# Row norms and expert sums shared with ScalarE and TensorE in a two-layer MoE transformer, with constant matmuls in the router's waits

### What does this kernel compute?

```python
y = jnp.concatenate([mix, mem_out], axis=-1) @ p['w_o']
x = _layer_norm(DEEPNORM_ALPHA * x + y, p['ln_g'][0], p['ln_b'][0])
f = _moe_ffn(x, router_w, router_bias, p['moe_w_in'], p['moe_w_out'])
x = _layer_norm(DEEPNORM_ALPHA * x + f, p['ln_g'][1], p['ln_b'][1])

def _layer_norm(x, g, b):
    xf = x.astype(F32)
    mu = jnp.mean(xf, axis=-1, keepdims=True)
    var = jnp.mean(jnp.square(xf - mu), axis=-1, keepdims=True)
    y = (xf - mu) * lax.rsqrt(var + LN_EPS) * g.astype(F32) + b.astype(F32)
    return y.astype(x.dtype)
```

### What was edited?

- The mean and the sum of squared deviations of row tiles 2 and 3 in the first norm of each layer, and of all four in the second, are computed by ScalarE (one Copy and one Square, each with an accumulated sum) in place of VectorE's batch-norm statistics. VectorE divides by D and adds the epsilon.
- In the second norm the sum of a row tile and its two scaled expert outputs is made by TensorE in PSUM for tiles 1 and 2 of layer 0 and tiles 1, 2 and 3 of layer 1. It takes float32 matmuls of 512 columns: two with the identity, four with a diagonal matrix of the gates, which ScalarE builds during the experts.
- VectorE's order of steps follows. Tile 3 of layer 0 is added right after the scaled row of tile 1.
- TensorE does 15 matmuls of constants per layer (`keep_busy`) into PSUM bank 7: three ahead of the transpose of row tile 3, five behind the logits, two behind the positions, two and three behind the first two token tables.
- Between the layers TensorE's sums stand behind the keys, the transposes of rows among and behind the values.

The diff, without the declarations of semaphores and of the tiles of gates and without the changed waits of GpSimd:

```diff
@@ constants @@
+PE_ROWS = ((1, 2), (1, 2, 3))
+SUM_BANKS = ((2, 6), (0, 2, 4))
...
@@ -591,10 +614,27 @@
                     act.wait_ge(*step_used(layer, st - 2))
                 a.copy(out_h[st % 2], wo_raw(layer, st)).then_inc(wo_h_a, 1)
 
-            def x_high(layer):
-                for t in range(TT):
-                    if layer == 1:
-                        kv_out(4 + t)
+            def row_stats(i, t, rows, scratch):
+
+                if i:
+                    act.wait_ge(var_a, i)
+                a.activation(scratch, rows, ACT.Copy, scale=-1.0 / D, accum_out=mv[:, t, 0:1]).then_inc(mean_a, 1)
+                act.wait_ge(mean_a, i + 1)
+                a.activation(scratch, rows, ACT.Square, bias=mv[:, t, 0:1], accum_out=mv[:, t, 1:2]).then_inc(var_a, 1)
+
+            def added_stats(layer, t):
+                if t in PE_ROWS[layer]:
+                    act.wait_ge(sum_mm, added_by_pe(layer, t))
+                else:
+                    act.wait_ge(yg_v, by_dve(layer, t))
+                row_stats(layer * 6 + 2 + t, t, added(layer, t), wh_f[:, 0:D])
+
+            def residual_stats(layer, t):
+                act.wait_ge(op_v, 2 * t + 2 + layer * 2 * TT)
+                row_stats(layer * 6 + t - 2, t, xrow[:, t, :], arena[:, 4096:4096 + D])
+
+            def x_high(layer, tiles=range(TT)):
+                for t in tiles:
                     for b in range(2):
                         act.wait_ge(tp_mm, 2 * layer * 2 * TT + 2 * t + b + 1)
                         a.copy(xh[:, 4 * b:4 * b + 4, t * P:(t + 1) * P],
@@ -736,6 +776,10 @@
                 rows_high(1, 1)
                 step(0, 0)
                 step(1, 1)
+                act.wait_ge(gates_v, layer + 1)
+                for n, t in enumerate(PE_ROWS[layer]):
+                    for kk in range(2):
+                        a.activation(gate_turn[2 * n + kk], ident[:, :], ACT.Copy, scale=near_gate[:, kk, t:t + 1]).then_inc(turn_a, 1)
                 with act.Fori(0, (E - 4) // 2) as i:
                     step(0, 2 * i + 2)
                     step(1, 2 * i + 3)
@@ -826,7 +872,16 @@
                 moe(layer)
                 if layer == 0:
                     memory_of_layer_1()
-                    x_high(1)
+                    kv_out(4)
+                    kv_out(5)
+                for t in range(TT):
+                    if layer == 0 and t == TT - 1:
+                        kv_out(6)
+                        x_high(1, (0,))
+                    added_stats(layer, t)
+                if layer == 0:
+                    kv_out(7)
+                    x_high(1, (1, 2, 3))
 
 
         @block.vector
@@ -988,6 +1043,21 @@
                     dve.wait_ge(ln_in, 32 * (i + 1))
                 own.mark(v_.scalar_tensor_tensor(out=xrow[:, t, :], in0=xrow[:, t, :], scalar=mv[:, t, 0:1], in1=lnp[:, 0, :],
                                                  op0=ALU.subtract, op1=ALU.mult))
+                dve.wait_ge(ln_rs, i * TT + t + 1)
+                own.wait()
+                v_.scalar_tensor_tensor(out=xrow[:, t, :], in0=xrow[:, t, :], scalar=rstd[:, t:t + 1], in1=lnp[:, 1, :],
+                                        op0=ALU.mult, op1=ALU.add).then_inc(row_ready, 1)
+
+            def norm_scaled(t, rows):
+                v_.scalar_tensor_tensor(out=xrow[:, t, :], in0=rows, scalar=mv[:, t, 0:1], in1=lnp[:, 0, :],
+                                        op0=ALU.add, op1=ALU.mult).then_inc(v_order, 1)
+                own.n = own.n + 1
+
+            def norm_variance(s, t):
+                dve.wait_ge(var_a, s + 1)
+                v_.tensor_scalar(mv[:, t, 1:2], mv[:, t, 1:2], 1.0 / D, LN_EPS, ALU.mult, ALU.add).then_inc(ln_var, 1)
+
+            def norm_last(i, t):
                 dve.wait_ge(ln_rs, i * TT + t + 1)
                 own.wait()
                 v_.scalar_tensor_tensor(out=xrow[:, t, :], in0=xrow[:, t, :], scalar=rstd[:, t:t + 1], in1=lnp[:, 1, :],
@@ -1033,10 +1103,13 @@
                 xT_half(layer, 1)
                 wo_low(layer, first + 8)
                 wo_low(layer, first + 9)
-                for t in range(2, TT):
-                    add(t)
-                    norm_head(2 * layer, t)
-                    norm_mid(2 * layer, t)
+                add(2)
+                add(3)
+                for t in (2, 3):
+                    norm_variance(layer * 6 + t - 2, t)
+                    norm_scaled(t, xrow[:, t, :])
+                norm_last(2 * layer, 2)
+                norm_last(2 * layer, 3)
                 xT_half(layer, TT - 2)
                 xT_half(layer, TT - 1)
 
@@ -1231,16 +1305,38 @@
 
             def combine(layer):
                 i = 2 * layer + 1
-                for t in range(TT):
+                own.wait()
+                dve.nop().then_inc(x_final, 1)
+
+                def add_outputs(t):
                     for k in range(2):
                         dve.wait_ge(yg_in[2 * t + k], 16 * (layer + 1))
                         v_.scalar_tensor_tensor(out=xrow[:, t, :], in0=yg[:, 2 * t + k, :], scalar=near_gate[:, k, t:t + 1],
                                                 in1=xrow[:, t, :], op0=ALU.mult, op1=ALU.add).then_inc(yg_v, 1)
-                        dve.wait_ge(yg_v, 2 * t + k + 1 + layer * 2 * TT)
-                    norm_head(i, t)
-                    norm_mid(i, t)
-                    if layer == 0 and t >= 2:
-                        x_low(1, t - 2)
+                        dve.wait_ge(yg_v, by_dve(layer, t) - 1 + k)
+
+                def scaled(t):
+                    s = layer * 6 + 2 + t
+                    if t == 0:
+                        dve.wait_ge(ln_in, 32 * (i + 1))
+                    norm_variance(s, t)
+                    norm_scaled(t, added(layer, t))
+
+                add_outputs(0)
+                scaled(0)
+                scaled(1)
+                norm_last(i, 0)
+                if layer == 0:
+                    add_outputs(3)
+                scaled(2)
+                norm_last(i, 1)
+                if layer == 0:
+                    x_low(1, 0)
+                scaled(3)
+                norm_last(i, 2)
+                norm_last(i, 3)
+                if layer == 0:
+                    x_low(1, 1)
 
             def conv_taps(ct, first, last):
 
@@ -1567,17 +1663,32 @@
                     if st in (TURN_AFTER, TURN_AFTER + 1):
                         x_transpose(2 * layer + 1, st - TURN_AFTER)
 
+            def keep_busy(n):
+
+                for _ in range(n):
+                    t_.matmul(ps[:, 7, :].rearrange("p (a n) -> p a n", a=4), ident[:, :], ones[:, :].unsqueeze(1).to_broadcast([P, 4, P]),
+                              start=True, stop=True)
+
             def route(layer):
                 pe.wait_ge(op_v, layer * 2 * TT + 5)
-                for t in range(TT):
-                    if t >= 2:
-                        x_transpose(2 * layer + 1, t)
+
+                def logits(t):
                     pe.wait_ge(xT_a, layer * TT + t + 1)
                     pe.wait_ge(xT_v, layer * TT + t + 1)
                     for k in range(KD):
                         ins = t_.matmul(ps[:, 4, t * E:(t + 1) * E], xT[:, k, t * P:(t + 1) * P], rw[:, k, :],
                                         start=(k == 0), stop=(k == KD - 1))
-                ins.then_inc(rt_mm, 1)
+                    return ins
+
+                logits(0)
+                logits(1)
+                x_transpose(2 * layer + 1, 2)
+                pe.wait_ge(op_v, layer * 2 * TT + 8)
+                keep_busy(3)
+                x_transpose(2 * layer + 1, 3)
+                logits(2)
+                logits(3).then_inc(rt_mm, 1)
+                keep_busy(5)
                 pe.wait_ge(pick_v, 1 + layer)
 
                 t_.matmul(ps[:, 5, 0:(TT + 1) * E], before[:, :], both[:, :, :], start=True, stop=False, skip_group_check=True)
@@ -1585,6 +1696,7 @@
                     ins = t_.matmul(ps[:, 5, (u + 1) * E:(TT + 1) * E], ones_b[:, :], both[:, u, :].unsqueeze(1).to_broadcast([P, TT - u, E]),
                                     start=False, stop=True, skip_group_check=True)
                 ins.then_inc(pos_mm, 1)
+                keep_busy(2)
 
             def token_sums(where, group):
 
@@ -1768,6 +1882,22 @@
                     t_.matmul(ps[:, 3, :], ones[:, :], gl[:, ct % 2, :], start=(ct == 0), stop=(ct == KD - 1)).then_inc(var_mm, 1)
                 pe.wait_ge(var_v, 1)
 
+            def add_outputs(layer):
+
+                pe.wait_ge(x_final, layer + 1)
+                pe.wait_ge(y_a, E + layer * E)
+                for n, t in enumerate(PE_ROWS[layer]):
+                    pe.wait_ge(turn_a, 2 * (len(PE_ROWS[0]) * layer + n) + 2)
+                    for half in range(2):
+                        cols = slice(half * 512, half * 512 + 512)
+                        t_.matmul(ps[:, SUM_BANKS[layer][n] + half, :], ident[:, :], xrow[:, t, cols], start=True, stop=False)
+                    for k in range(2):
```

(43 more changed lines are left out.)

### What did one profiled run look like?

The page is one execution under the profiler, slowest core; times in us unless marked ns, Lnnn a source line. Parts: engine busy times, 40 slices in busy tenths (PEclk is TensorE's granted clock), DMA queues, the critical chain, the costliest instruction groups (busy, mean ns, idle before and its releaser), DMA issues.

```text
span 1462.5 us, 16286 instructions
## 1 busy us (share of the span) xinstructions
PE 1263.9 (86%) x5785; PEld 1000.8 (68%) x5785; DVE 992.5 (68%) x1036; ACT 746.1 (51%) x893; POOL 107.6 (7%) x153
## 2 busy tenths in 40 slices
PE   8999998798387999999849999999847799999970
PEld 7878776476366888888647778757645688888850
DVE  2234243466568888888484887867666888888857
ACT  3133233341245777777425565736223577777740
POOL 0001001101200000000030000000020000000003
PEclk9999998999589999999989999999957899999995
DMA  8421110001667999999941211000066799999934
GB/s 300 134 77 58 59 68 30 0 0 34 253 229 278 388 411 395 409 410 375 313 157 35 81 58 58 29 29 0 1 244 244 271 369 405 404 403 401 393 138 172
DMA packets 99215, 296.73 MB, mean 203 GB/s; under 512 B 6964, under 2 KB 33588, under 8 KB 99158
## 3 DMA queue, kind: packets, MB, share of 16 engines
q1 hardware_dynamic: 87638, 254.01, 46.5%
q0 software_dynamic: 6912, 25.17, 4.6%
q10 hardware_dynamic: 4608, 16.78, 2.8%
HBM read 272.87 MB, written 23.07 MB: 202 GB/s over the span
## 4 chain that ended last, share of the span: by engine, by line
PE 71%; DVE 14%; ACT 6%; issue 3%; POOL 2%; DMA 2%; ACTq 1%; SPq 0%; POOLq 0%; DVEq 0%
PE ps L1429 20%; PE ps L1430 19%; PE ps L1431 19%; DVE wl L1154 3%; ACT wh L710 3%; PE ps L1484 2%; PE ps L1610 2%; ACT arena L698 2%; DVE wl L1004 1%; PE ps L1523 1%; PE ps L1507 1%; POOL arena L558 1%; DVE stats L979 1%; POOL rstd L501 1%; PE ps L1496 1%
## 5 line engine op out<-in xcount | busy, mean ns | idle before, releaser
L1154 DVE TENSOR_TENSOR xl<-ring,xh 128x2048 fp32r<-128x2048 f32 x128 | 292.5, 2285 | 26.9 <-ACT xh L710 26.6
L710 ACT CAST xh<-ring 128x2048 fp32r<-128x2048 f32 x128 | 244.1, 1909 | 41.0 <-PE ps L1431 39.8
L1154 DVE TENSOR_TENSOR wl<-ring,wh 128x2048 fp32r<-128x2048 f32 x64 | 146.6, 2291 | 60.5 <-ACT wh L710 58.9
L1429 PE MATMUL ps<-xh,xgTh 128*128 128x512 f32 x376 | 154.3, 410 | 25.9 <-DVE xl L1154 15.6
L710 ACT CAST wh<-ring 128x2048 fp32r<-128x2048 f32 x64 | 122.3, 1910 | 65.6 <-PE ps L1431 47.6
L1430 PE MATMUL ps<-xh,xgTl 128*128 128x512 f32 x376 | 150.0, 399 | 0.0
L1431 PE MATMUL ps<-xl,xgTh 128*128 128x512 f32 x376 | 149.8, 398 | 0.0
L1429 PE MATMUL ps<-xh,wh 128*128 128x512 f32 x288 | 116.3, 404 | 3.8 <-DVE wl L851 3.6
L1431 PE MATMUL ps<-xl,wh 128*128 128x512 f32 x288 | 113.2, 393 | 0.0
L1430 PE MATMUL ps<-xh,wl 128*128 128x512 f32 x288 | 113.1, 393 | 0.0
L1429 PE MATMUL ps<-wh,xh 128*128 128x256 f32 (+1 forms) x256 | 92.1, 360 | 21.1 <-DVE wl L1004 15.8
(11 more groups left out here) (236 smaller groups left out, 2576.0 us busy)
## 6 DMA issues: line engine op xcount, KB each, us to landing
ring<-in_l_moe_w_in SPq DMA_DIRECT2D x128, 1024.0 KB, 7.2
ring<-in_l_moe_w_out SPq DMA_DIRECT2D x64, 1024.0 KB, 7.1
ring<-in_l_w_in SPq DMA_DIRECT2D x22, 1024.0 KB, 5.6
near<-arena ACTq DMA_DIRECT2D x32, 512.0 KB, 6.7
ring<-in_l_w_o SPq DMA_DIRECT2D x10, 1024.0 KB, 4.7
ring<-in_l_mem_wkv SPq DMA_DIRECT2D x4, 1024.0 KB, 9.5
rows<-xrow SPq DMA_DIRECT2D x8, 512.0 KB, 11.0
xrow<-in_x SPq DMA_DIRECT2D x4, 512.0 KB, 5.2
```

The lines of the kernel that those rows point to most:

```text
L710: a.copy(wq_h[q % 3], ring[:, slot_of(n), :]).then_inc(wq_a, 1)
L1154: v_.tensor_tensor(wq_l[q % 3], ring[:, slot_of(n), :], wq_h[q % 3].bitcast(F32), ALU.subtract).then_inc(chunks_used, 1)
L1429: t_.matmul(dst, hi, moving_hi, start=first, stop=False)
```

### How long did it take before?

| | before |
| --- | --- |
| median of three runs | 1461.39 us (1460.21 to 1467.57) |
| the profiled execution's own time | 1464.33 us |
| its span in the trace | 1462.5 us |
| TensorE matmuls busy | 1263.9 us (86%) |
| VectorE busy | 992.5 us (68%) |
| ScalarE busy | 746.1 us (51%) |
| granted TensorE clock, 365 to 405 us (router, layer 0) | 0.50 |
| granted TensorE clock, 1430 to 1462 us (end) | 0.50 |
| chain that ended last: TensorE, VectorE, ScalarE | 71%, 14%, 6% |

### What happened to the run time?

Faster: a run takes 1.5% less time than it did.

The changed kernel took 1440.77 us (median; 1436.34 to 1447.85), beside 1464.19 us for the kernel before in the same comparison. The ratio is 0.9853, with a 95% interval of 0.9818 to 0.9887, so it saves 17 to 27 us. The profiled execution took 1439.89 us.

A forecast was written before the change was run, and what follows sets the result against it. The prediction took VectorE's chain of row norms to set the time at the router, between the layers and at the end. Savings of 4 us in the routers, 4 between the layers and 5 at the end gave 1448 us, range 1437 to 1457.

The forecast's parts named there:

- Router: 2 us per layer forecast: At each layer's router, tile 3 ready some 2 us sooner, tile 2 about 2.5 us later; 2 us off per layer.
- the expert's first eight transposes: After the router, the first expert's transposes save 0.9 us if the constants restore the clock, judged by 1.97 us at half clock.
- the logits: At the router, the last 3.56 us of logits halve if the constant matmuls restore the clock.
- The constants, which the forecast counted on to restore the clock: Three constant matmuls ahead of tile 3's transpose cost 2.6 us at full clock, about 5 us at half.
- Seam: 4 us forecast: Between the layers TensorE gains two 5.2 us sums, VectorE loses work; layer 1's first matmul comes about 4 us sooner.
- End: 5 us forecast: At the end, TensorE's three tiles take some 16 us, statistics and last steps about 6.5, store 3; some 5 us sooner.
- The way to the other side: Clock stays at half: constants delay routers about 4 us a layer, end's sums take 27 us; about 1469 us; slower: 0.06.

### Why the prediction came out as it did

The forecast was 1448 us from 1461, a gain of 13; the kernel took 1440.77 us, inside the range, at a ratio of 0.9853 (0.9818 to 0.9887). The measured gain is 23 us, nearly twice the forecast one.

Four kinds of stages are told apart below. The router of a layer runs from the residual add of row tile 2 to the router's sigmoid and from there to the first expert matmul; the seam runs from the last expert matmul of layer 0 to the first matmul of layer 1, and the end from the last expert matmul of layer 1 to the end. The change touches these, and they give 21.1 us.

**The main cause.** The gain comes from VectorE's chain of row norms: ScalarE takes the statistics, and the steps of two row tiles are interleaved. A kernel with these two alone, without the constants and with every sum on VectorE, took 1430.41 us, a ratio of 0.9795 to the kernel before, and saves 22.8 us in the touched stages, where the full change saves 21.1. The interleaved order with all statistics on VectorE took 1451.43 us and saves 8.4 us there. So some 14 of the 22.8 us are the statistics', on top of the order; the two kernels also differ by a step in the order behind the experts, and the statistics without the new order were not run. The constants and TensorE's sums are not what made the kernel faster: the constants take about 1 us per layer off the way from the sigmoid to the first expert matmul, the sums about 1 us off the seam, and they cost more than that ahead of the sigmoid and at the end. The other 8 us by which the profile of the full change is longer than that of the two parts alone lie in stages that no edit touches (3.0 us in layer 0's attention, 3.3 ahead of layer 1's router, 1.6 in the experts), and their cause stays open.

**Router: 2 us per layer forecast, 3.5 to 3.8 measured up to the sigmoid and 1.1 to 1.7 more up to the first expert matmul.** The steps were right in kind: tile 3's row came 1.6 us sooner (2 forecast), tile 2's 3.0 us later (2.5 forecast; it was ready 6.0 us after its add and is now at 9.1), the constants cost 3.4 us in the line at half clock and then full, and the expert's first eight transposes went from 1.97 to 1.09 us. The forecast's terms make its 2 us only with the constants at their price at full clock (2 - 2.6 + 1.8 + 0.9 = 2.1). The term that was mis-sized is the logits: only tile 3's 3.56 us were halved. But in the kernel before tile 2's logits, at half clock too, also stood behind tile 3's last step, which ended at 370.43 us:

```profile
371.18 3.57 PE L1578 MATMUL ps<-rw,arena 128*128 128x16 f32 x16 [4.59 <-DVE arena L839]
```

In the changed kernel they have moved behind the constants as well, and the logits of both tiles together took 3.64 us.

**The constants, which the forecast counted on to restore the clock.** The clock is back behind them, but they weren't needed for it here. With the constant matmuls left out, the router came to its sigmoid 2.3 to 2.6 us sooner still (16.41 and 16.39 us), with the granted clock at 1.00 in the logits; two tiles' transposes and logits run as one piece there. That is not certain: of six such stretches without constants (three kernels, two layers) three had full clock and three had half, with 6.85 us for the logits. In the eight stretches with constants the logits took 3.64 us seven times and 4.18 us once. So no stretch with constants stayed at half clock, but they have a price where the row is already waiting: with ScalarE's statistics the way from the add to the sigmoid took 18.55 to 18.99 us in five stretches with them and 20.2 in the sixth, where they took 4.85 us at a clock of mostly 0.50; without them it took 16.4 us three times and 19.5 once, at half clock. Where the row is not yet there, with the first norm's statistics left on VectorE, nothing waits for them and that way took 16.8 to 17.1 us. The Trainium skill tells of the two levels in "TensorE: Matmul & The Clock Gate", section "Part 1: The HAM clock gate": the throttled clock is the default state and activity releases it, and the point at which it does differs between runs of one kernel. A trace here agrees, between the two layers of one execution: in the kernel with ScalarE's statistics and the order alone, the same logits took 3.75 us in layer 0 and 6.85 us, at a granted clock of 0.50, in layer 1.

**Seam: 4 us forecast, 6.3 measured.** The forecast's reason was that VectorE loses the adds of two tiles and four statistics. Of the two the statistics weigh more: with all sums back on VectorE the seam was 43.75 us beside 42.80, so TensorE's two sums are worth some 1 us of it. With the statistics of these norms back on VectorE it was 44.87 us. Step by step it went from 49.10 us to 47.99 with the order alone, to 43.80 with ScalarE's statistics added, and to 42.80 with the full change.

**End: 5 us forecast, 4.7 measured.** The size was right, and so were its terms: 16 us for TensorE (1412.56 to 1428.65 us, with the first gate part cold at 5.79 us), and about 6.4 us from there to the end of VectorE's last step. What was missed is that the way without TensorE is shorter. With all sums back on VectorE and the statistics on ScalarE the end took 34.49 us, 3.7 us less than with TensorE's sums, so there the part of the change that looked like its core costs time. By the rows some 1.2 us of the 3.7 are VectorE's order, which that run changed as well (tile 2's last step ahead of tile 3's scaling), and 2.2 us the cold first gate part; no run takes these two apart.

**The sum.** The touched stages gave 21.1 us against 13, and the 8 us that were missing lie in the routers (6) and the seam (2). The experts took 2.1 us more in this profile, and 5.2 us of the difference between the two profiles lie in layer 0's attention, which the change doesn't touch. Over the eight kernels profiled here it took 350.3 to 358.5 us, and 358.3 in one of the edited ones. That part is not the change's, as far as these runs show.

**The way to the other side**, a clock that stays at half behind the constants and in the sums, didn't come: the clock was at 1.00 by the logits, and the sums behind the first ran at 3.60 us. Its 1469 us do not follow from its terms either: 8 us in the routers and 11 at the end, on top of the forecast 1448, make 1467, and 1471 without the 4 us that the routers were to save.

### What carries over to other kernels?

When a chain of one engine sets a stage, count what is left on it per tile after each relief, and compare that with the engine that takes the work. Here VectorE with statistics moved away needs about 5.2 us a tile in a filled order (2.60 for the two adds, 1.27 for the scaling, 1.28 for the last step), TensorE's sums 5.15 us plus a cold start, so at the end the second relief bought nothing and the stage was 3.7 us longer with it. Two means for one end must be tried apart: in the router of layer 0 the constants and ScalarE's statistics, each without the other, gave 5.4 and 6.1 us, and together 3.8. Put filler work where its engine would wait anyway: ahead of an operand that was already there it cost 2.3 to 2.6 us beside the same kernel without it, and gained 0.5 us only beside the one router of layer 1 that ran at half clock without it.

### What did the runs show of the hardware that had not been expected?

- One and the same piece of TensorE work, 16 records of transposes begun at half clock and then 32 of narrow logits with no gap, was granted full clock in the logits in three of six stretches (3.75 to 3.99 us) and half in the other three (6.85 us, TensorE being busy for 10.3 us at 0.50 in one of them). The idle time ahead was 3.6 to 3.7 us in the first three, and 3.2, 4.6 and 4.6 us in the others, so a longer or shorter wait alone does not tell them apart.
- ScalarE's two passes with accumulated sums over a 128x1024 row tile took 1.06 and 1.15 us, each with a read of the accumulator of 0.19 us behind it: 2.6 us from the end of the sums until VectorE can go on (1412.65 to 1415.22 us in the changed kernel), against 1.6 us of VectorE's own statistics (1441.84 to 1443.47 us with the order alone). The move lengthens the latency of one tile; in these kernels another tile's steps fill it.
